# Value units ahead of q and k, paired squares in a norm, and a last store in smaller pieces

## What was changed

In `upfront` the two value units stand ahead of the q and k units, in both layers; the weights' buffer is given free after the last k unit. The first norm of the second layer uses pairs. The stores of x are listed by pieces of feature blocks; those of the last chunk of the second layer are blocks 0-3, 4-5, 6 and 7, all others blocks 0-3 and 4-7 as before. With pieces given to every call of `ple`, the store of blocks 0-3 is listed behind block 3 and not behind block 7.

```diff
 def upfront(p, n, l):
-    run_all(weave([q_unit(p, l, ("A", l, 0), 0, 0, n, p.bank8, p.bank8), k_unit(p, l, ("A", l, 0), 128, 0, n, p.bank8, p.bank8),
-                   v_unit(p, l, ("A", l, 0), 0, 2 * n, p.bank8), v_unit(p, l, ("A", l, 0), 0, 2 * n + 1, p.bank8)]))
+    run_all(weave([v_unit(p, l, ("A", l, 0), 0, 2 * n, p.bank8), v_unit(p, l, ("A", l, 0), 0, 2 * n + 1, p.bank8),
+                   q_unit(p, l, ("A", l, 0), 0, 0, n, p.bank8, p.bank8), k_unit(p, l, ("A", l, 0), 128, 0, n, p.bank8, p.bank8)]))
...
+def store_x(p, l, n, m0, m1):
+    p.add("store_x", l=l, n=n, m0=m0, m1=m1)
+    p.tick("xst%d%d" % (n, m0 // 4), l, 16)
...
-def ple(p, l, n, ms):
+def ple(p, l, n, ms, pieces):
...
-    if ms[-1] == 7:
-        for hh in range(2):
-            p.add("store_x", l=l, n=n, hh=hh)
-            p.tick("xst%d%d" % (n, hh), l, 16)
+        for m0, m1 in pieces:
+            if m1 == m2 + 1:
+                store_x(p, l, n, m0, m1)
...
-        p.wdone(("A", l, 0), ("v", l, 0, 7))
+        p.wdone(("A", l, 0), ("k", l, 0, 3))
...
+            pieces = ((0, 4), (4, 6), (6, 7), (7, 8)) if last_layer and k == NTC - 1 else ((0, 4), (4, 8))
+            ple(p, l, k, (0, 1, 2), pieces)
             if k == 0:
                 norm_b(p, l, "ple", 3, True)
             if not last_layer:
                 if k >= 1:
-                    norm_b(p, l + 1, "mix", k - 1, False)
+                    norm_b(p, l + 1, "mix", k - 1, True)
...
                 if k >= 2:
                     upfront(p, k - 2, l + 1)
-                ple(p, l, k, (4, 5, 6, 7))
-                norm_a(p, l + 1, "mix", k, False)
+                ple(p, l, k, (4, 5, 6, 7), pieces)
+                norm_a(p, l + 1, "mix", k, True)
...
         upfront(p, 2, l + 1)
-        norm_b(p, l + 1, "mix", 3, False)
+        norm_b(p, l + 1, "mix", 3, True)
         upfront(p, 3, l + 1)
```

More of the change, by code:

```diff
@@ L809, in make_plan @@
         for k in range(NTC):
-            ple(p, l, k, (0, 1, 2))
+            pieces = ((0, 4), (4, 6), (6, 7), (7, 8)) if last_layer and k == NTC - 1 else ((0, 4), (4, 8))
+            ple(p, l, k, (0, 1, 2), pieces)
             if k == 0:
@@ L814, in make_plan @@
                 if k >= 1:
-                    norm_b(p, l + 1, "mix", k - 1, False)
+                    norm_b(p, l + 1, "mix", k - 1, True)
                     if k <= 2:
                         clear_x(p, l + 1, k - 1)
-                ple(p, l, k, (3,))
+                ple(p, l, k, (3,), pieces)
                 if k >= 2:
                     upfront(p, k - 2, l + 1)
-                ple(p, l, k, (4, 5, 6, 7))
-                norm_a(p, l + 1, "mix", k, False)
+                ple(p, l, k, (4, 5, 6, 7), pieces)
+                norm_a(p, l + 1, "mix", k, True)
             else:
-                ple(p, l, k, (3, 4, 5, 6, 7))
+                ple(p, l, k, (3, 4, 5, 6, 7), pieces)
         if last_layer:
@@ L1716, in sync_program @@
                 elif do == "store_x":
-                    l, n, hh = p["l"], p["n"], p["hh"]
+                    l, n, m0, m1 = p["l"], p["n"], p["m0"], p["m1"]
                     dst = y_v if l == n_layers - 1 else xs_v
-                    w.wait_ge("x", at["x", (l, "ple", n, 4 * hh + 3)])
-                    e.dma_start(out=dst[:, 4 * hh:4 * hh + 4, n * TC:(n + 1) * TC], in_=X[:, n, 4 * hh:4 * hh + 4, :]).then_inc(sem["xst%d%d" % (n, hh)], 16)
+                    w.wait_ge("x", at["x", (l, "ple", n, m1 - 1)])
+                    e.dma_start(out=dst[:, m0:m1, n * TC:(n + 1) * TC], in_=X[:, n, m0:m1, :]).then_inc(sem["xst%d%d" % (n, m0 // 4)], 16)
             for n in range(NTC):
```

## The program it belongs to

```python
for l in range(2):
    h = rmsnorm(x, norm_mix_g[l])
    qa, ka, va, qb, kb, vb, ga, gb = split(h @ w_in[l])
    qa, ka, qb, kb = [rmsnorm per head of 64 features]
    ya = dilated_mixer(qa, ka, va)             # 8 heads, three strided windows
    yb = banded_attention(qb, kb, vb, sink)    # 8 query heads, 2 key/value heads
    merged = sigmoid(ga) * (ya @ w_branch_a[l]) + sigmoid(gb) * (yb @ w_branch_b[l])
    x = x + merged @ w_out[l]
    h = rmsnorm(x, norm_ffn_g[l])
    x = x + (silu(h @ w_ffn_gate[l]) * (h @ w_ffn_up[l])) @ w_ffn_down[l]
    h = rmsnorm(x, norm_ple_g[l])
    x = x + sigmoid(h @ w_ple_gate[l]) * (p[l] @ w_ple_proj[l])
```

## Where the time went without the edit

| | |
|---|---|
| median of 3 runs | 2290.15 us (2288.94 to 2483.41) |
| the profiled execution's own time | 2290.6 us |
| its span on the slowest core (core 1) | 2289.0 us |
| spans of the eight cores | 2282.9 to 2289.0 us |
| TensorE busy | 2100.7 us (92%) |
| VectorE busy | 1175.3 us (51%) |
| ScalarE busy | 948.2 us (41%) |

### Profiler output for the unedited kernel

One profiled execution on the slowest core, in us unless ns is written; L12 is line 12 of the kernel. 1 busy time (PEld: TensorE's weight loads), 2 busy tenths in 40 slices (PEclk: granted clock), 3 DMA queues, 4 the chain that ended last, 5 costly groups with the idle time before them and its releaser, 6 DMA issues.

```text
span 2289.0 us, 34377 instructions; the slowest of 8 cores (2282.9 to 2289.0 us)
## 1 busy us (share of the span) xinstructions
PE 2100.7 (92%) x11296; PEld 1028.9 (45%) x11296; DVE 1175.3 (51%) x1931; ACT 948.2 (41%) x1527; POOL 186.7 (8%) x201
## 2 busy tenths in 40 slices
PE   5888778899999999999988887798999999999998
PEld 1655533344444444444446454243444444444443
DVE  3788876565421222126856887755555112211276
ACT  4677886444221001113656778844343110011132
POOL 4110000010100000000130100000101000000000
PEclk9999999999999999999999999999999999999999
DMA  8641522465735303531253414313736532052113
GB/s 224 116 56 29 90 56 38 56 81 95 102 44 72 37 1 46 70 38 28 97 101 74 52 29 85 74 20 56 128 56 92 77 39 37 1 80 36 24 33 137
DMA packets 233796, 149.28 MB, mean 65 GB/s; under 512 B 87515, under 2 KB 211579, under 8 KB 233595
## 3 DMA queue, kind: packets, MB, share of 16 engines
q0 software_dynamic: 152240, 85.01, 29.4%
q1 hardware_dynamic: 81388, 62.08, 9.3%
HBM read 211.07 MB, written 21.00 MB: 101 GB/s over the span
## 4 chain that ended last, share of the span: by engine, by line
PE 78%; ACT 9%; issue 6%; DVE 4%; DMA 2%; ACTq 0%; DVEq 0%; POOL 0%; SPq 0%; POOLq 0%
PE ps L1228 27%; PE ps L1202 14%; PE ps L1239 13%; PE ps L1213 4%; PE ps L1099 4%; PE ps L1250 4%; PE ps L1174 3%; ACT YP L1318 3%; PE ps L1153 2%; DMA ring<-w_in 1%; PE ps L1151 1%; ACT scr L1308 1%; PE ps L1117 1%; PE ps L1089 1%; PE ps L1108 1%
## 5 line engine op out<-in xcount | busy, mean ns | idle before, releaser
L1228 PE MATMUL ps<-hT,ring 128*128 128x512 bf16 x2816 | 608.8, 379 | 0.0
L1228 PEld LDWEIGHTS ps<-hT,ring 128*128 128x128 bf16 x2816 | 275.6, 98 | 332.2
L1318 ACT ACTIVATE YP<-ps 128x512 bf16<-128x512 f32 x504 | 291.2, 592 | 192.5 <-PE ps L1153 189.5
L1353 ACT ACTIVATE scr<-ps 128x512 f32<-128x512 f32 x176 | 95.5, 595 | 629.7 <-PE ps L1228 629.7
L1573 DVE TENSOR_TENSOR G<-ps,scr 128x512 bf16<-128x512 f32 x176 | 113.3, 685 | 464.9 <-PE ps L1228 464.9
L1239 PE MATMUL ps<-G,YP 128*128 128x512 bf16 x1408 | 305.2, 379 | 0.0
L1174 PE MATMUL ps<-YP,G 128*128 128x128 bf16 (+2 forms) x1272 | 201.2, 260 | 66.9 <-DVE X L1505 28.3
L1099 PE MATMUL ps<-hT,ring 128*128 128x512 bf16 x832 | 249.1, 396 | 12.0 <-DMA ring<-w_in 8.5
L1202 PE MATMUL ps<-hT,ring 128*128 128x512 bf16 x1024 | 243.8, 385 | 17.1 <-ACT scr L1346 13.3
L1496 DVE TENSOR_TENSOR YP<-YP,Ebuf 128x512 bf16<-128x512 bf16 x504 | 202.9, 420 | 106.7 <-ACT YP L1318 102.7
L1239 PEld LDWEIGHTS ps<-G,YP 128*128 128x128 bf16 x1408 | 137.8, 98 | 166.1
(11 more groups left out here) (104 smaller groups left out, 2143.0 us busy)
## 6 DMA issues: line engine op xcount, KB each, us to landing
ring<-w_in POOLq DMA_DIRECT2D x42, 512.0 KB, 9.8
X<-x SPq DMA_DIRECT2D x16, 1024.0 KB, 15.6
YP<-w_ffn_down POOLq DMA_DIRECT2D x8, 1408.0 KB, 18.5
ring<-w_ffn_gate POOLq DMA_DIRECT2D x20, 512.0 KB, 8.4
ring<-w_ffn_up POOLq DMA_DIRECT2D x20, 512.0 KB, 10.7
ring<-w_out POOLq DMA_DIRECT2D x8, 1024.0 KB, 11.2
xscr<-X SPq DMA_DIRECT2D x8, 1024.0 KB, 4.3
X<-xscr SPq DMA_DIRECT2D x8, 1024.0 KB, 12.3
```

The source lines that it names most:

```text
L1228: m = e.matmul(psb[u["bank"][wi, n]][:, :], lhsT=Wgu[:, wi, k, mi * 128:(mi + 1) * 128], rhs=hc(k, n), start=(k == 0), stop=(k == 7))
L1318: e.activation(out=P[st["p"]][:, :], in_=psb[st["s"]][:, :], func=AF.Exp).then_inc(sem["prob"], 1)
```

## A guess before measuring

No single engine was taken as saturated in this stretch; the order of the units sets which engine waits. The terms +10 - 4.5 - 5 - 2 = -1.5 us gave 2288.5 us, range 2282 to 2297 us.

## Measured

Slower: a run takes 0.78% more time than it did.

The changed kernel took 2308.76 us (median) against 2290.45 us for the kernel before: a ratio of 1.0078, 95% interval 1.0061 to 1.0095, or about 18 us slower. The range given ended at 2297 us. In one of the four executions of each kernel, as in some of the kernels further down, the cores of one die show a lower granted clock and a time some per cent longer (2483.41 and 2486.5 us); ratios and stages are of the others.

The account below looks back on a forecast made before the run.

Parts of the forecast that it names:

- +10 us in the first layer: First layer, values first: 3.5 us lost in chunk 0, 3.5 us in chunk 1, about 3 us before the first score.
- -9.5 us in the second: Second layer: 4.5 us gained up to the last norm and 5 us at the start of attention.
- -2 us at the end: Last store: 1 MB takes 4.2 us; a quarter of it should save about 2 us.
- 3.5 us for each of two chunks: First layer, chunks 0 and 1: nothing covers ScalarE's 3.7 us of squares; 3.5 us lost in each.
- 3 us for the bare finish: First layer, end of chunk 3: k's finish stands bare, costing about 3 us before the first score.
- Second layer up to the last norm: Waits for squares and four products fewer per norm (0.9 us each): together 4.5 us gained up to the last norm.
- the wait for q to vanish and the one for k to stay: Second layer's norms: the new order gives TensorE's wait for q to value work and leaves the one for k.
- the added sum on VectorE had more than 1 us of slack each time: Second layer's norms: VectorE's added sum for paired squares has more than 1 us of slack each time.
- Start of attention in the second layer: TensorE's 5.98 us wait for the values' trip through HBM is nearly all given back: 5 us gained.
- the values leave earlier: Second layer: the values leave for HBM some 7 us earlier than before.
- the first score moves little: Second layer, start of attention: the first score moves little while the values leave some 7 us earlier.
- The strongest way to a slower end: First layer loses 3.5 us in all four chunks plus the bare finish; values' trip, queue-bound, gains nothing: about 2300 us.

## Review

### Why the prediction was wrong

The forecast was 2288.5 us, within 2282 to 2297 us, by +10 us in the first layer, -9.5 us in the second and -2 us at the end. The kernel took 2308.76 us. The main cause is the order of the units in the first layer: with the value units ahead of q and k, TensorE has nothing to do while ScalarE makes the next chunk's squares (waits of 3.36 and 3.41 us in place of pairs of 0.8 us), waits longer for the squares of q and k (6.5 us in all, 2.6 before), and k's finish stands bare before attention (3.23 us, 0.7 us before). With the order put back in the first layer alone the end came at 2287.9 us in place of 2305.1 us (median of cores 4 to 7), within 2.2 us of the kernel before on those cores. The step of the forecast that failed most is the second layer, told as a gain of 9.5 us and measured as a loss of 5 us.

1. **First layer, direction right, size short: +10 us forecast, +15.5 us at the first sums of values, +16.5 us by the end of the layer.** The mechanism held. I had charged 3.5 us for each of two chunks, because nothing covers the squares, and 3 us for the bare finish. A chunk went from 12.2 us to between 16.3 and 16.8 us on seven cores (17.7 us on core 1); with TensorE kept busy in the waits it took 15.7 us, so the lost cover is 3.5 us. TensorE's waits for squares, for q and k and for the first score grew by 9.9 us in all (3.3, 2.6 and 0.7 us to 6.8, 6.5 and 3.2 us), about what was forecast. The term left out is the clock behind a wait: the granted clock was 0.50, and the sums of squares took 3.46 us at 0.43 us each where 0.22 us is the higher clock's pace. Keeping TensorE busy with useless products brought the first score 1.8 us and the first sums 4.4 us earlier. So 4.4 us are the clock, and some 11 us are left for the cover, the waits and the bare finish. About 1 us more comes between the first sums and the end of attention; where was not pursued.

2. **Second layer up to the last norm, the sign wrong: -4.5 us forecast.** On one core the sums of the last norm's squares began 1203.35 - 1183.84 = 19.5 us late, and TensorE had come to the first norm's at 1120.88 - 1.53 = 1119.35 instead of 1102.11 us, 17.2 us late: a loss of 2.3 us. I had taken the wait for q to vanish and the one for k to stay. The waits grew instead: the one for k became 2.84 us twice, where TensorE had waited 0.38 us for q and 1.86 us for k, and 2.78 us at the third chunk (1.80 us before). On ScalarE the squares of k stand behind the Ln and Exp of q, and no value products are left to run meanwhile. And I wrote that the added sum on VectorE had more than 1 us of slack each time: TensorE waited 1.53 us for it in two norms, more than the 0.86 us that four products fewer save. With the old order in both layers and pairs kept, the last product of the second layer's gate started 0.5 us late: pairs come to about nothing.

3. **Start of attention in the second layer: -5 us forecast, a loss of about 1 us.** That the values leave earlier was right: the wait of 5.98 us for their trip through HBM went to zero. That the first score moves little was wrong. It went from 19.5 us late (the norm) to 1226.31 - 1201.76 = 24.6 us late. The last block of the norm finds 24 narrow value products plus all of q and k still to do, since eight narrow products are half the work that eight wide ones of q were; they ran at the lower clock (25 in 5.18 us, where 23 had taken 2.67 us elsewhere); and k's finish then stood bare for 3.23 us. The first products behind the first score were slow too, and the first sums came 1236.12 - 1215.53 = 20.6 us late. The lower clock was no newcomer here: in the kernel before, six wide products of q behind that block took 2.72 us, and the granted clock was 0.51 from 1216 to 1220 us, behind the wait for HBM.

4. **The end, right: -2 us forecast, -2.2 us measured.** A piece of 256 KB landed in 2.4 us, the 1 MB piece in 4.2 us.

The strongest way to a slower end was told as a first layer that loses the full 3.5 us in all four chunks and the bare finish besides, with the values' trip gaining nothing, at 2300 us. It had no clock in it and gave the second layer no loss at all. Of the miss of 20 us, about 6 us lie in the first layer's size and about 14 us in the second layer, from a gain of 9.5 us to a loss of 5 us.

With the order of before in both layers and the paired squares and small stores kept, the kernel took 0.9992 of the kernel before (0.9980 to 1.0003): the other two parts are worth at most 2 us or so. With the order of before in the first layer alone it ended 4 us later on cores 4 to 7 (2287.9 and 2283.9 us), so what the second layer lost is its order too. Not settled by a run is how much of that is the lower clock and how much the waits, since no kernel kept TensorE busy there.

### What to carry to other kernels

Before moving work that depends on nothing, ask which wait it covers: value products here stood beside another engine's squares, and what counts is not when they start but what TensorE does in that wait. A wait that an earlier start removes (5.98 us for HBM) is to be set against those that come bare behind the units now last, here k's finish at 3.2 us plus slow products. TensorE's idle times of 3.2 to 3.4 us were followed here by products at 0.43 us in place of 0.22 us; price the first products behind such a one at the lower clock too.

### What was not expected of the hardware

Idle time of TensorE had a price beyond its own length, and not always. Two waits of 0.85 and 0.78 us with four products between them left the clock at the higher level (0.215 us a product); one wait of 3.36 us was followed by 0.43 us a product, at a granted clock of 0.50, and 28 products whose results nobody uses, put into that wait, were followed by 0.215 us again. The Trainium skill, page "TensorE: Matmul & The Clock Gate", section "Part 1: The HAM clock gate", says that the clock follows how busy the array has been, with two levels; these rows agree. The clock did not fall behind every wait of a given length: of the two waits of 2.84 us where the layers meet, the products behind the first ran at the higher clock and those behind the second at the lower (core 1: eight in 1.89 us, then eight in 3.36 us).
